# Fixed columns for the routing weights, with VectorE's loop over the heads written out by parity

**Profile.** The page is one execution under the profiler, slowest core; times in us unless marked ns, Lnnn a source line. Parts: engine busy times, 40 slices in busy tenths (PEclk is TensorE's granted clock), DMA queues, the critical chain, the costliest instruction groups (busy, mean ns, idle before and its releaser), DMA issues.

```text
span 1274.5 us, 16866 instructions
## 1 busy us (share of the span) xinstructions
PE 1120.4 (88%) x5387; PEld 778.9 (61%) x5387; DVE 703.2 (55%) x1627; ACT 487.9 (38%) x924; POOL 636.9 (50%) x447
## 2 busy tenths in 40 slices
PE   5989999999999999999779787787888987887877
PEld 5869999999998899985435343352443433433332
DVE  4535555554542333334866666676666766667543
ACT  4554566655565767522222212221232222322111
POOL 2376675567764666651445443444444454544430
PEclk9999999999999999999899898999899999999889
DMA  6453434343434443961999999999999999999995
GB/s 240 121 169 90 115 103 111 99 127 96 123 100 116 130 135 102 292 218 55 411 417 417 419 421 415 421 420 418 422 416 420 422 421 422 421 422 421 421 422 218
DMA packets 168532, 355.21 MB, mean 279 GB/s; under 512 B 7983, under 2 KB 131374, under 8 KB 135598
## 3 DMA queue, kind: packets, MB, share of 16 engines
q0 software_dynamic: 36864, 268.45, 50.8%
q1 hardware_dynamic: 131630, 86.27, 23.2%
HBM read 353.65 MB, written 1.05 MB: 278 GB/s over the span
## 4 chain that ended last, share of the span: by engine, by line
PE 47%; DMA 37%; ACT 5%; issue 4%; DVE 3%; POOL 3%; DVEq 0%; POOLq 0%; ACTq 0%; SPq 0%
DMA top<-peer_uv_dram,route 16%; DMA scratch<-peer_uv_dram,route 14%; PE ps L1783 10%; PE ps L1434 7%; PE ps L1435 7%; PE ps L1436 7%; DMA gate_part<-peer_uv_dram,route 4%; PE ps L1746 3%; POOL split L906 2%; PE ps L1731 2%; PE ps L1594 2%; DMA front<-in_w_branch_dram 2%; ACT split L554 2%; PE ps L1613 2%; PE ps L1612 2%
## 5 line engine op out<-in xcount | busy, mean ns | idle before, releaser
L906 POOL TENSOR_TENSOR split<-front,split 128x1024 fp32r<-128x1024 f32 x123 | 296.8, 2423 | 185.1 <-ACT split L554 185.0
L1783 PE MATMUL ps<-top 128*128 128x512 f32 x448 | 211.5, 626 | 52.7 <-ACT top L862 52.7
L1434 PE MATMUL ps<-split 128*128 128x256 f32 (+1 forms) x768 | 242.6, 316 | 9.3 <-POOL split L906 5.0
L1436 PE MATMUL ps<-split 128*128 128x256 f32 (+1 forms) x768 | 225.9, 294 | 0.0
L1435 PE MATMUL ps<-split 128*128 128x256 f32 (+1 forms) x768 | 225.8, 294 | 0.0
L955 POOL DMA_INDIRECT top<-peer_uv_dram,route x112 | 126.9, 1133 | 151.8 <-PE ps L1783 134.6
L1783 PEld LDWEIGHTS ps<-top 128*128 128x128 f32 x448 | 87.5, 200 | 169.0 <-issue 98.9
L554 ACT ACTIVATE split<-front 128x1024 fp32r<-128x1024 f32 x128 | 133.6, 1056 | 143.2 <-PE ps L1436 88.1
L1302 DVE CUSTOM_DVE_ANT_0 top<-top,scratch 128x1024 f32<-128x1024 f32 x112 | 137.3, 1226 | 84.0 <-DMA top<-peer_uv_dram,route 83.9
L1434 PEld LDWEIGHTS ps<-split 128*128 128x128 f32 x768 | 148.2, 193 | 16.8 <-issue 8.7
L1783 PE MATMUL ps<-gate_part,top 128*128 128x512 f32 x192 | 108.5, 726 | 52.6 <-ACT top L862 52.6
(11 more groups left out here) (269 smaller groups left out, 1875.0 us busy)
## 6 DMA issues: line engine op xcount, KB each, us to landing
front<-in_w_in_dram SPq DMA_DIRECT2D x88, 512.0 KB, 3.8
front<-in_w_branch_dram SPq DMA_DIRECT2D x24, 512.0 KB, 5.0
front<-in_w_mem_kv_dram SPq DMA_DIRECT2D x16, 512.0 KB, 3.9
branch_part<-in_peer_w_q_dram SPq DMA_DIRECT2D x8, 1024.0 KB, 25.1
top<-in_w_out_dram SPq DMA_DIRECT2D x8, 512.0 KB, 6.7
top<-peer_uv_dram,route POOLq DMA_INDIRECT x112, 26.4
cst<-constants_dram SPq DMA_DIRECT2D x1, 1480.5 KB, 9.3
scratch<-in_x_dram SPq DMA_DIRECT2D x2, 512.0 KB, 4.2
```

What stands on the lines that cost most here:

```text
L906: pool.tensor_tensor(halves[i % 3][:, 1], raw[i % 3], halves[i % 3][:, 0], ALU.subtract).then_inc(lo_ready, 1)
L1434: pe.matmul(dst, lhs[0], rhs[0], start=first, stop=False)
L1436: return pe.matmul(dst, lhs[1], rhs[0], start=False, stop=last)
L1783: ins = pe.matmul(ps[:, 2 * c + half, :], diag[:, k % 8, :], rows_uv[k][:, D + half * 512:D + (half + 1) * 512], start=False, stop=last an ...
```

**Starting point.**

- time, median of 3 runs: 1276.32 us (1276.07 to 1277.4)
- the profiled execution: 1276.32 us, span 1274.5 us
- TensorE busy (matmul): 1120.4 us, 88%
- VectorE busy: 703.2 us, 55%
- ScalarE busy: 487.9 us, 38%
- GpSimd busy: 636.9 us, 50%
- gathers' queue, share of 16 DMA engines' span: 50.8%, 268.45 MB
- instruction queues: 0.34 MB, 0.1%, and 0.14 MB, 0.0%
- one gather into "top", from issue to landing, median: 26.4 us

**Reference program.**

```
def peer_ffn(h, w_q, keys1, keys2, u, v):          # 8 heads, top 16 of 16384 experts
    q = (hf @ w_q).reshape(T, Hh, 2, 128)
    s1 = einsum('thd,nd->thn', q[:, :, 0], keys1)
    s2 = einsum('thd,nd->thn', q[:, :, 1], keys2)
    v1, i1 = top_k(s1, 16)
    v2, i2 = top_k(s2, 16)
    cand = (v1[..., :, None] + v2[..., None, :]).reshape(T, Hh, 256)
    sc, ci = top_k(cand, 16)
    experts = i1[ci // 16] * 128 + i2[ci % 16]
    wts = softmax(sc)
    act = gelu(einsum('td,thkd->thk', h_c, u[e_c]))
    out = einsum('thk,thkd->td', wts * act, v[e_c])
```

**Patch.** The weights of (parity, chunk) were addressed with a column computed from `par`, which for VectorE's inner loop was a register. Now there are four separate tiles, chosen in Python, and addresses are constants. For that VectorE's body has to know the parity when the program is written: its loop over heads 1 to 6 (an outer loop of 3 and an inner one of 2, with one copy of the body) becomes head 1 written out, a loop of two turns with two copies of the body (heads 2 to 5), and head 6 written out. With heads 0 and 7 that makes six copies of the body where there were three. The set of head 0 is now 0 and was 1.

```diff
--- before.py
+++ after.py
@@ -317,13 +317,7 @@
         neg = small_of(2)
         sums = small_of(2)
         rsum = small_of(2)
-        AT_WTS = at_route[0]
-        small_of(2 * NC * TOPK)
-
-        def wts(par, c, a=0, b=TOPK):
-
-            return route[:, bass.ds(par * (NC * TOPK) + (AT_WTS + c * TOPK + a), b - a)]
-
+        wts = [[small_of(TOPK) for _ in range(NC)] for _ in range(2)]
         acts = [small_of(TOPK) for _ in range(NC)]
         gelu = [small_of(TOPK) for _ in range(NC)]
         coef = [small_of(TOPK) for _ in range(NC)]
@@ -1288,12 +1282,12 @@
                                          op0=ALU.mult, op1=ALU.add).then_inc(done("idx_ready"), 1)
                 assert step[0] == RSTEPS
 
-            def weigh(n, par, c):
+            def weigh(n, out):
 
                 on(dve, "exps", n)
                 dve.reciprocal(rsum[:, 0:1], sums[:, 0:1]).then_inc(done("weighed"), 1)
                 dve.wait_ge(done("weighed"), n * 2 + 1)
-                dve.tensor_scalar(wts(par, c), ex, rsum[:, 0:1], None, ALU.mult).then_inc(done("weighed"), 1)
+                dve.tensor_scalar(out, ex, rsum[:, 0:1], None, ALU.mult).then_inc(done("weighed"), 1)
 
             def dot(n, c, k):
 
@@ -1307,7 +1301,7 @@
                 a, b = g * GROUP, (g + 1) * GROUP
                 dve.wait_ge(done("weighed"), n * 2 + 2)
                 dve.wait_ge(done("gelu"), n * NG + (g + 1))
-                dve.tensor_tensor(coef[c][:, a:b], gelu[c][:, a:b], wts(weights, c, a, b), ALU.mult).then_inc(done("coef"), 1)
+                dve.tensor_tensor(coef[c][:, a:b], gelu[c][:, a:b], weights[:, a:b], ALU.mult).then_inc(done("coef"), 1)
 
             def add_out(c):
 
@@ -1318,15 +1312,15 @@
             def unit_dve(n, c, par, steps, first=False, last=False):
 
 
-                other = par * -1 + 1
+                before_w, after_w = (wts[par][0], wts[1 - par][0]) if c else (wts[1 - par][1], wts[par][1])
                 for k in range(TOPK):
                     dot(n, c, k)
                     if k == 0 and not first:
-                        coefficients(n - 1, 1 - c, NG - 1, par if c else other)
+                        coefficients(n - 1, 1 - c, NG - 1, before_w)
                     elif k and k % GROUP == 0:
-                        coefficients(n, c, k // GROUP - 1, par)
+                        coefficients(n, c, k // GROUP - 1, wts[par][c])
                     if k == 7 and not first and not last:
-                        weigh(n + 1, other if c else par, 1 - c)
+                        weigh(n + 1, after_w)
                     if k == 12 and last:
                         add_out(0)
                     if k >= 3 and steps is not None:
@@ -1378,17 +1372,19 @@
                 add_x1(1, half)
                 turned_x1(1, half)
             norm_dve(1)
-            weigh(0, 1, 0)
+            weigh(0, wts[0][0])
             whole_route(1, 1)
-            weigh(1, 1, 1)
+            weigh(1, wts[0][1])
             for c in range(NC):
                 dve.wait_ge(t_h2[c], 4)
-            body_dve(0, 1, True, True)
-            with dve.Fori(0, (PHEADS - 2) // 2) as j:
-                with dve.Fori(0, 2) as par:
-                    body_dve(j * 2 + par + 1, par, True)
-            body_dve(PHEADS - 1, 0, False)
-            coefficients(UNITS - 1, 1, NG - 1, 0)
+            body_dve(0, 0, True, True)
+            body_dve(1, 1, True)
+            with dve.Fori(1, (PHEADS - 2) // 2) as j:
+                for par in range(2):
+                    body_dve(j * 2 + par, par, True)
+            body_dve(PHEADS - 2, 0, True)
+            body_dve(PHEADS - 1, 1, False)
+            coefficients(UNITS - 1, 1, NG - 1, wts[1][1])
             add_out(1)
 
         @block.tensor
```

**After the run.** Slower: a run takes 0.7% more time than it did.

The changed kernel took 1286.4 us (1283.09 to 1287.13, 6 runs) where the kernel before took 1276.99 us: ratio 1.007, interval 1.0057 to 1.0084. It is slower by about 9 us, and the prediction said 1276.2 us with a range up to 1278.4 us. The profiled execution took 1286.1 us, with a span of 1284.3 us (1274.5 before).

A forecast was written before the change was run, and what follows sets the result against it. The prediction took the DMA transfers of the gathers (637 us) to bound the last 640 us or so. Its terms summed to 0 us, under 0.5 us either way, giving 1276.2 us, range 1274.6 to 1278.4 us.

The forecast's parts named there:

- The bound: Last 640 us or so: transfers bound; 256 gathers of 2.49 us need 637 us, and VectorE's dot products wait for them.
- The worth of the fixed columns: VectorE at line 1310: removes some 2.9 us of register work; rows freed 0.07 us earlier only queue longer, so 0 us.
- the price of the longer code: VectorE's body, three copies added: code loading is 0.1% of the DMA time, so nothing was added to the sum.
- The way to the other side: During gathers: one VectorE code fetch taking 26.4 us uses up 13.5 us, about 1289 us; slower by over 0.2%: 0.07.
- the row buffers' slack of 13.5 us: Gather loop: 16 buffers make a turn of 39.9 us and a gather lands 26.4 us after issue, so about ten stay queued.

**Why the prediction was wrong.**

**The cause of the 9.4 us.** Writing out VectorE's loop (six copies of its body for three) made nine more fetches of 8 KB of its code during the gathers (26 packets in the instruction queue q14 for 17). Each set back one of the 16 DMA engines by 0.96 us, and a gather is complete only when all 16 have delivered (each shows as 128 packets of 8 KB, one for each of its rows, and 16 of 4 bytes), so each fetch moved all later gathers, and the dot products that wait for them, by 0.96 us. The records of single DMA packets show the time going: the fetch itself took 0.33 us, and the gather's packet that started as the fetch ended took 0.97 us, where the median is 0.31 us. In the changed kernel 14 of some 25,500 gather packets from 750 to 1255 us took over 0.6 us, and each of the 14 lies right behind an instruction packet. Nearly all transfers still ended at about 1257 us in both kernels, while that one engine ran on alone, at a DMA share of 0.06 to 0.07, for some eleven microseconds (to 1269.9 us). Four kernels give the price: with 0 more fetches (fixed columns, loops as before) the time was 0.9993 of before; with 6 (all heads written out) it rose by 0.44% or 5.6 us (4.6 us by the medians); with 9 (the change) by 9.4 us; with 32 (loops as before, 256 semaphore increments that nothing waits for added to the body) by 32.75 us. That is 0.94 to 1.05 us for each, or 0.77 us by the medians of the run with 6.

**The bound was right.** The forecast said that the gathers bound this part and that VectorE only waits for them. With 5.7 us of extra work after each of six heads VectorE held up nothing: 1276.16 us against 1277.29.

**The worth of the fixed columns was right.** The forecast said 0 us for taking away some 2.9 us of register work, since a row freed a little earlier only queues longer. With the fixed columns and the loops as before the kernel took 1276.47 us, ratio 0.9993 (0.9981 to 1.0005).

**The step that failed is the price of the longer code.** The forecast saw the three added copies and set them to zero, because code loading had 0.1% of the DMA time. That share is an average over 16 engines and the whole span. Code comes in single packets of 8 KB, each on one engine. The steps of the rows and the tail of a single engine show that every row waits for the engine that is last, and with the engines at a share of 1.02 that one could not catch up. The nine fetches cost 9.4 us and not 0. Even the time of the packets themselves, 0.33 us each in the trace, would have said 3 us for nine, more than the range allowed.

**The way to the other side had the wrong mechanism.** It took one fetch to be stuck behind the gathers until the row buffers' slack of 13.5 us was used up, and priced that at 1289 us. The time was near by luck, for the reason was another: the longest such wait was 5.68 us, at the loop's jump back, and cost nothing: held up for as long after each of six heads, the kernel before was no slower (1276.16 us). The gathered rows went from 3.95 us late (against the kernel before) ahead of it to 6.87 us late 15 rows on, which is 2.92 us, the price of the three fetches between. The loss was many small steps on the transfers' side. With a chance of 0.07 for slower, this way was also rated too low.

**What made a loop expensive.** With one copy of the body in the loop, VectorE's code was fetched once: from 750 to 1170 us, five heads, there was no 8 KB packet. With two copies in a loop of two turns it was fetched in both turns, with two fetches within 5.3 us at the jump back. In the changed kernel 8 KB lasted for 20 dot products, so one copy (32 dot products) is about 13 KB and two are about 26 KB by this estimate; somewhere between lies what stays loaded, if this estimate holds. The run with 256 semaphore increments added to the single copy showed the same with no loop written out: six fetches in each turn. The Trainium skill, "Runtime: NRT & Kernel Launch", section "Instruction fetch mechanics", says that a taken branch whose target is outside the loaded window forces a DMA fetch before execution goes on; the wait of 5.68 us with its two packets at the jump back agrees. The same section calls the cost of crossing a block, there of 16 KiB, mostly hidden. For VectorE's own time this case agrees (with all heads written out it never waited over 2.2 us for a row or for code between its dot products); for the time of a kernel bound by its transfers the measurement says otherwise, 0.94 to 1.05 us for each fetch of 8 KB.

**What stays open.** Why the gather's packet behind a fetch of VectorE's code takes 0.97 us and not 0.31 was not tried; behind ScalarE's it took 0.69 us. The Trainium skill, "DMA: Bandwidth & Descriptors", section "Queues, rings and completion order", says that an engine takes turns between its queues by whole packets of several descriptors; no run here shows whether that makes the difference. Nor does the trace name the engine of a packet, so that the one behind is also the one with VectorE's code is inferred: from the steps behind its fetches, and from their absence behind three of ScalarE's (778.5, 946.7 and 1115.5 us, in the run with ScalarE's loop written out). One fetch of VectorE's, at 749.6 us in the kernel before, moved the rows by only 0.33 us, though the packet behind it took 0.97 us too; an engine that is not yet the last one would explain that, but it was not tested.

**What to carry to other kernels.**

When all DMA engines are full, count the code that the engines fetch meanwhile as work of one DMA engine, not as its bytes over sixteen: here about 1 us for each 8 KB of VectorE's code. Writing out a loop to make addresses constant can then cost more than the register work it saves (here 9.4 us for 2.9 us of work that cost nothing), above all when the longer body no longer stays loaded and is fetched again in each turn; first ask if the state that forces the parity is needed at all (here one set of weights was enough, with the loop left small). At the end of the transfers, a DMA share of one sixteenth for several microseconds is the sign of one engine that is behind.

**What the runs showed of the hardware that was not expected.**

- An 8 KB fetch of VectorE's code, itself 0.33 us long, set the gathers back by 0.96 us, since the gather's packet right behind it took 0.97 us where most take 0.31 us. Packets of 16 KB in the other instruction queue (at 1109.3 us in the kernel before and 1118.0 us in the changed one, about 1.1 us long, the gather's packet behind each 0.77 us) showed no step in the rows.
- The setback stays with one engine while gathers are queued deep enough: it was some eleven microseconds behind in the changed kernel, with the others not delayed. With 32 more fetches the others ended some 20 us later as well.
